# Forget gates inside V, spatial mixing two tiles behind its projection, bfloat16 prefix sums: one transformer layer on 8 cores

## The diff under test

The forget gates' matmuls are issued behind V tiles 15, 19 and 27 in place of behind all of V, with the operations of ScalarE and VectorE placed to match. Spatial mixing of tile i comes behind the projection of tile i + 2; that of the last two tiles comes behind the first four of the gate units' groups, which use PSUM banks 4 to 7 first. The prefix sums read bfloat16 operands: a strict triangle and the 0, 1 choice matrix. The first dense weights are requested once the first x tile has landed.

```diff
--- before.py
+++ after.py
@@ -69,7 +69,7 @@
         ones_bf = cv(c, 256, BF16); c += 256
         ident_f = cv(c, 512); c += 512
         triU_f = cv(c, 512); c += 512
-        triS_f = cv(c, 512); c += 512
+        triS_bf = cv(c, 256, BF16); c += 256
         ones_f = cv(c, 512); c += 512
         iota_f = cv(c, 512); c += 512
         bgT = cv(c, 128); c += 128
@@ -152,7 +152,7 @@
         Lg = cv(TR, 1152).rearrange("p (i n) -> p i n", i=8)
         posm = cv(TR + 1280, 1024).rearrange("p (i n) -> p i n", i=8)
         gate = cv(TR + 2304, 1024).rearrange("p (i n) -> p i n", i=8)
-        Mm = cv(TR + 3328, 1024).rearrange("p (i n) -> p i n", i=8)
+        Mm = cv(TR + 3328, 512, BF16).rearrange("p (i n) -> p i n", i=8)
         rc = [TR + 6400 + 32 * i for i in range(11)]
         r_gmax, r_gsum, r_pg, r_m1, r_m2, r_d, r_ed, r_den, r_w1, r_g1, r_g2 = [cv(o, 32) for o in rc]
         r_goh, r_gsh, r_pen = [cv(TR + 6752 + 128 * i, 128).rearrange("p (i g) -> p i g", i=8) for i in range(3)]
@@ -322,6 +322,8 @@
             e.dma_start(out=wf, in_=wfF_d.rearrange("p (k n) -> p k n", k=16)).then_inc(s_wf, 16)
             for u in range(ND):
 
+                if u == 0:
+                    e.wait_ge(s_xs[0], 16)
                 if u == 1:
                     e.wait_ge(s_xn, 8)
                 if u == 2:
@@ -437,25 +439,27 @@
                 for k in range(16):
                     t = e.matmul(ps[:, n % 4, :], hTs(k, (n % 16) * 128, 128), w3[:, k, :], start=(k == 0), stop=(k == 15))
                 t.then_inc(s_vmm, 1)
-
-            e.wait_ge(s_wf, 16)
-            for i in range(16):
-                for k in range(16):
-                    t = e.matmul(ps[:, 7, i * 8:(i + 1) * 8], hTs(k, i * 128, 128), wf[:, k, :], start=(k == 0), stop=(k == 15))
-            t.then_inc(s_f, 1)
-            e.wait_ge(s_fa, 2)
-            e.wait_ge(s_qln, 32)
-            for i in range(16):
-                t = e.matmul(ps[:, 5, i * 8:(i + 1) * 8], ones_f, spt[:, i * 8:(i + 1) * 8], start=True, stop=True)
-            t.then_inc(s_f, 1)
-            for i in range(16):
-                t = e.matmul(ps[:, 6, i * 8:(i + 1) * 8], triU_f, spt[:, i * 8:(i + 1) * 8], start=True, stop=True)
-            t.then_inc(s_f, 1)
-            e.wait_ge(s_fd, 24)
-            psO = psf(4, 2)
-            for i in range(8):
-                t = e.transpose(psO[0:16, i * 128:(i + 1) * 128], Xhl[:, i, :], ident_f)
-            t.then_inc(s_f, 1)
+                if n == 15:
+                    e.wait_ge(s_wf, 16)
+                    for i in range(16):
+                        for k in range(16):
+                            t = e.matmul(ps[:, 7, i * 8:(i + 1) * 8], hTs(k, i * 128, 128), wf[:, k, :], start=(k == 0), stop=(k == 15))
+                    t.then_inc(s_f, 1)
+                if n == 19:
+                    e.wait_ge(s_fa, 2)
+                    e.wait_ge(s_qln, 32)
+                    for i in range(16):
+                        t = e.matmul(ps[:, 5, i * 8:(i + 1) * 8], ones_f, spt[:, i * 8:(i + 1) * 8], start=True, stop=True)
+                    t.then_inc(s_f, 1)
+                    for i in range(16):
+                        t = e.matmul(ps[:, 6, i * 8:(i + 1) * 8], triU_f, spt[:, i * 8:(i + 1) * 8], start=True, stop=True)
+                    t.then_inc(s_f, 1)
+                if n == 27:
+                    e.wait_ge(s_fd, 24)
+                    psO = psf(4, 2)
+                    for i in range(8):
+                        t = e.transpose(psO[0:16, i * 128:(i + 1) * 128], Xhl[:, i, :], ident_f)
+                    t.then_inc(s_f, 1)
 
             for m in range(32, 48):
                 n = m - 32
@@ -549,10 +553,7 @@
                         t = e.matmul(ps[:, 4 + 2 * (i % 2) + blk, :], hTo[:, k, i * 128:(i + 1) * 128], w3[:, k, :], start=(k == 0), stop=(k == 15))
                 t.then_inc(s_vp, 1)
 
-            vproj(0)
-            for i in range(8):
-                if i < 7:
-                    vproj(i + 1)
+            def spatial(i):
                 e.wait_ge(s_vl, 3 * (i + 1))
                 if i == 0:
                     e.wait_ge(s_ug, 16)
@@ -564,22 +565,33 @@
                     t = e.matmul(psX[:, g * 128:(g + 1) * 128], vn[:, i, g * 128:(g + 1) * 128], wsTm[:, g, :], start=True, stop=True)
                 t.then_inc(s_sp, 1)
 
+
+            vproj(0)
+            vproj(1)
+            for i in range(6):
+                vproj(i + 2)
+                spatial(i)
+
             for n in range(4):
                 for q in range(16):
                     w3, s_w, v = w16(U_G + 3 * n + q // 8)
                     if q % 8 == 0:
                         e.wait_ge(s_w, v)
                     if n == 0 and q < 8:
-                        if q == 0:
-                            e.wait_ge(s_spb, 8)
-                            e.wait_ge(s_vg, 8)
+                        if q == 4:
+                            spatial(6)
+                            spatial(7)
+                        if q < 4:
+                            e.wait_ge(s_vg, 7 + q // 2)
+                        else:
+                            e.wait_ge(s_spb, 7 + (q - 4) // 2)
                     elif q >= 8:
                         e.wait_ge(s_sga, 16 * n + q - 7)
                     else:
                         e.wait_ge(s_m1, 16 * (n - 1) + 8 + q + 1)
                     cc, tg = (q % 8) // 2, q % 2
                     for k in range(16):
-                        t = e.matmul(ps[:, q % 8, :], w3[:, k, cc * 128:(cc + 1) * 128], hTo[:, k, tg * 512:(tg + 1) * 512], start=(k == 0), stop=(k == 15))
+                        t = e.matmul(ps[:, (q + 4) % 8, :], w3[:, k, cc * 128:(cc + 1) * 128], hTo[:, k, tg * 512:(tg + 1) * 512], start=(k == 0), stop=(k == 15))
                     t.then_inc(s_sig, 1)
                 w3, s_w, v = w16(U_G + 3 * n + 2)
                 e.wait_ge(s_w, v)
@@ -594,7 +606,7 @@
                         else:
                             e.wait_ge(s_m1, 16 * n + 2 * q + r - 7)
                         for k in range(8):
-                            t = e.matmul(ps[:, b, :], w3[:, 8 * r + k, cc * 128:(cc + 1) * 128], (uT if r == 0 else oT)[:, k, tg * 512:(tg + 1) * 512], start=(k == 0), stop=(k == 7))
+                            t = e.matmul(ps[:, (b + 4) % 8, :], w3[:, 8 * r + k, cc * 128:(cc + 1) * 128], (uT if r == 0 else oT)[:, k, tg * 512:(tg + 1) * 512], start=(k == 0), stop=(k == 7))
                         t.then_inc(s_pj, 1)
 
             def out_unit(n, i):
@@ -647,7 +659,7 @@
             e.wait_ge(s_rd, 21)
             for i in range(8):
                 for i2 in range(i + 1):
-                    t = e.matmul(ps[:, 6, i * 32:(i + 1) * 32], (triS_f if i2 == i else ones_f), Mm[:, i2, :], start=(i2 == 0), stop=(i2 == i))
+                    t = e.matmul(ps[:, 6, i * 32:(i + 1) * 32], (triS_bf if i2 == i else ones_bf), Mm[:, i2, :], start=(i2 == 0), stop=(i2 == i))
             t.then_inc(s_pos, 1)
 
 
@@ -808,12 +820,14 @@
             for n in range(1, 32, 2):
                 e.wait_ge(s_vmm, n + 1)
                 e.activation(out=Vv[:, n % 16, (n // 16) * 4:(n // 16 + 1) * 4, 0:128], in_=ps[:, n % 4, :].rearrange("p (h d) -> p h d", h=4), func=AF.Copy).then_inc(s_va, 1)
-            e.wait_ge(s_fd, 1)
-            e.activation(out=fz, in_=fz, func=AF.Exp, scale=-1.0).then_inc(s_fa, 1)
-            e.wait_ge(s_fa, 1)
-            e.activation(out=spt, in_=fz, func=AF.Ln, bias=onec).then_inc(s_fa, 1)
-            e.wait_ge(s_fd, 24)
-            e.activation(out=Eq, in_=Xo[:, 32:64], func=AF.Exp, scale=SCALE).then_inc(s_fa, 1)
+                if n == 15:
+                    e.wait_ge(s_fd, 1)
+                    e.activation(out=fz, in_=fz, func=AF.Exp, scale=-1.0).then_inc(s_fa, 1)
+                    e.wait_ge(s_fa, 1)
+                    e.activation(out=spt, in_=fz, func=AF.Ln, bias=onec).then_inc(s_fa, 1)
+                if n == 29:
+                    e.wait_ge(s_fd, 24)
+                    e.activation(out=Eq, in_=Xo[:, 32:64], func=AF.Exp, scale=SCALE).then_inc(s_fa, 1)
             for m in range(32, 48):
                 qk_act(m, m % 4)
             e.wait_ge(s_fd, 29)
@@ -848,15 +862,14 @@
             for n in range(4):
                 for q in range(16):
                     e.wait_ge(s_sig, 16 * n + q + 1)
-                    if q == 0:
-                        if n == 0:
-                            e.wait_ge(s_vl, 24)
-                            e.wait_ge(s_vr, 8)
-                        elif n >= 2:
-                            e.wait_ge(s_mx, 8 * (n - 1))
+                    if n == 0 and q == 8:
+                        e.wait_ge(s_vl, 24)
+                        e.wait_ge(s_vr, 8)
+                    if n >= 2 and q == 0:
+                        e.wait_ge(s_mx, 8 * (n - 1))
                     dst = (sgS if q < 8 else sgF)[n % 2]
                     bcol = n * 4 + (q % 8) // 2 + (16 if q >= 8 else 0)
```

(66 more changed lines are left out.)

## What the kernel has to compute

```python
def chunked_sgu(u, v, ln_g, ln_b, w_s, b_s):
    B, S, _ = u.shape
    nc = S // CHUNK                       # CHUNK = 128
    v = layer_norm(v, ln_g, ln_b)
    vg = v.reshape(B, nc, CHUNK, SGU_GROUPS, SGU_GROUP_DIM)
    causal = jnp.tril(jnp.ones((CHUNK, CHUNK), dtype=bool))
    w = jnp.where(causal[None], w_s, jnp.zeros_like(w_s))
    s = jnp.einsum('gts,bcsgd->bctgd', w, vg) + b_s.T[None, None, :, :, None]
    return u * s.reshape(B, S, SGU_WIDTH)

def forgetting_attention(q, k, v, f_logit, q_g, k_g):
    q = rms_norm(q, q_g); k = rms_norm(k, k_g)
    c = jnp.cumsum(jax.nn.log_sigmoid(f_logit.astype(jnp.float32)), axis=1)
    # per query block: softmax of q.k * scale + c_q - c_k, causal, times v
    ...

def reference(x, ...):
    h = rms_norm(x, norm1_g[l])
    z = h @ w_in[l]                       # u, v, q, k, va, f_logit, gates
    u = jax.nn.gelu(z[..., OFF_U:OFF_V])
    v = jax.nn.gelu(z[..., OFF_V:OFF_Q])
    ...
    f_logit = z[..., OFF_F:OFF_GATE] + b_forget[l]
    gates = jax.nn.sigmoid(z[..., OFF_GATE:] + b_gate[l])
    y_sgu = chunked_sgu(u, v, ...) @ w_proj_sgu[l]
    y_fox = forgetting_attention(q, k, va, f_logit, ...) @ w_proj_fox[l]
    x = x + (g_sgu * y_sgu + g_fox * y_fox) @ w_out[l]
    h2 = rms_norm(x, norm2_g[l])
    # 32 experts in 4 groups, top 2 of the best group: silu(x Wg) * (x Wu) @ Wd
    return x + hierarchical_moe(h2, ...)
```

## Baseline

| | us |
|---|---|
| device time, median of 3 runs | 2348.06 (2347.76 to 2508.61) |
| the profiled execution | 2351.95 |
| its span, slowest core (0); the other cores | 2350.4; 2296.9 to 2348.3 |
| TensorE busy, share of the span | 1956.9, 83% |
| VectorE, ScalarE busy | 725.6, 471.9 |

### Profiler output for the unedited kernel

One profiled execution on the slowest core, in us unless ns is written; L12 is line 12 of the kernel. 1 busy time (PEld: TensorE's weight loads), 2 busy tenths in 40 slices (PEclk: granted clock), 3 DMA queues, 4 the chain that ended last, 5 costly groups with the idle time before them and its releaser, 6 DMA issues.

```text
span 2350.4 us, 32580 instructions; the slowest of 8 cores (2296.9 to 2350.4 us)
## 1 busy us (share of the span) xinstructions
PE 1956.9 (83%) x12962; PEld 1081.4 (46%) x13120; DVE 725.6 (31%) x1220; ACT 471.9 (20%) x718; POOL 294.6 (13%) x559
## 2 busy tenths in 40 slices
PE   3799989879879999999962688797979888796976
PEld 2344454654334444445751444454444545453542
DVE  3521012211632022123431144252524344252523
ACT  4742004872321111101200001101010101101010
POOL 0000001000001000000100112112121212112120
PEclk9999979999989999999866899899989999898998
DMA  8879979994976988777299998989898998989795
GB/s 226 184 94 125 117 99 118 125 110 81 117 117 111 136 122 126 114 193 135 37 116 127 185 199 170 201 178 207 166 206 167 217 210 169 202 173 208 164 209 202
DMA packets 80212, 362.24 MB, mean 154 GB/s; under 512 B 10464, under 2 KB 10592, under 8 KB 73696
## 3 DMA queue, kind: packets, MB, share of 16 engines
q0 software_dynamic: 73440, 321.98, 81.7%
q1 hardware_dynamic: 6624, 38.16, 4.8%
HBM read 607.60 MB, written 74.45 MB: 290 GB/s over the span
## 4 chain that ended last, share of the span: by engine, by line
PE 63%; DMA 23%; issue 4%; DVE 3%; ACT 3%; another core or an unknown queue 2%; POOL 1%; DVEq 0%; ACTq 0%; POOLq 0%; SPq 0%
DMA arena<-wx 16%; PE ps L582 9%; PE ps L747 9%; DMA arena<-wb 6%; PE ps L612 5%; PE ps L597 5%; PE ps L438 5%; PE ps L732 4%; PE ps L419 4%; PE ps L703 4%; PE ps L685 3%; PE ps L471 2%; PE ps L534 2%; PE ps L506 2%
## 5 line engine op out<-in xcount | busy, mean ns | idle before, releaser
L703 PE MATMUL ps<-arena 128*128 128x512 bf16 x1016 | 283.8, 436 | 176.7 <-DMA arena<-wx 132.6
L703 PEld LDWEIGHTS ps<-arena 128*128 128x128 bf16 x1024 | 104.2, 107 | 351.6 <-issue 271.1
L354 POOL DMA_DIRECT2D arena<-wx x258 | 137.7, 547 | 909.5 <-PE ps L703 439.8
L685 PE MATMUL ps<-arena 128*128 128x128 bf16 x4096 | 240.4, 219 | 1.2 <-issue 1.1
L685 PEld LDWEIGHTS ps<-arena 128*128 128x128 bf16 x4096 | 232.4, 98 | 1.6 <-issue 1.6
L747 PE MATMUL ps<-arena 128*128 128x512 bf16 x1008 | 221.9, 379 | 13.0 <-DVE arena L1173 11.8
L582 PE MATMUL ps<-arena 128*128 128x512 bf16 x1002 | 222.8, 382 | 4.1 <-DVE arena L1043 2.8
L1179 DVE TENSOR_TENSOR arena<-arena,ps 128x1024 f32<-128x1024 f32 x128 | 156.3, 1221 | 78.6 <-PE ps L747 78.3
L732 PE MATMUL ps<-arena 128*128 128x512 bf16 x480 | 125.9, 421 | 53.9 <-DMA arena<-wx 47.2
L747 PEld LDWEIGHTS ps<-arena 128*128 128x128 bf16 x1024 | 99.2, 98 | 135.8 <-issue 39.9
L582 PEld LDWEIGHTS ps<-arena 128*128 128x128 bf16 x1024 | 100.7, 98 | 125.6 <-issue 6.5
(11 more groups left out here) (176 smaller groups left out, 1982.6 us busy)
## 6 DMA issues: line engine op xcount, KB each, us to landing
arena<-wx POOLq DMA_DIRECT2D x258, 512.0 KB, 21.0
wb<-wx POOLq DMA_DIRECT2D x63, 1024.0 KB, 24.6
arena<-wb POOLq DMA_DIRECT2D x126, 512.0 KB, 25.1
arena<-wd POOLq DMA_DIRECT2D x104, 512.0 KB, 13.6
arena<-xo SPq DMA_DIRECT2D x16, 1024.0 KB, 13.1
arena<-xp SPq DMA_DIRECT2D x8, 1024.0 KB, 13.4
out<-arena SPq DMA_DIRECT2D x8, 1024.0 KB, 3.9
arena<-g1B SPq DMA_DIRECT2D x1, 1024.0 KB, 9.4
```

What stands on the lines that cost most here:

```text
L354: e.dma_start(out=dst[:, q * 2048:(q + 1) * 2048], in_=src[:, q * 2048:(q + 1) * 2048]).then_inc(s_w8[w8slot(j)], 16)
L685: t = e.matmul(psG[:, cc * 128:(cc + 1) * 128], h2[:, j, c_ * 128:(c_ + 1) * 128], Sm[:, j, :], start=(j == 0), stop=(j == 7))
L703: t = e.matmul(ps[:, bank, :], XeT[ex % 2][:, c_, :], w3[:, k, :], start=(c_ == 0), stop=(c_ == 15))
```

## Forecast, written ahead of the run

The prediction took TensorE to bound the kernel up to the router, and weight waits in the expert stage. Its terms, 7 + 17 + 1 + 1 = 26 us off 2348 us, gave 2322 us, range 2303 to 2340 us.

## Measured

New time over old: 0.9898, so faster.

The kernel takes 2325.85 us (median of 4 runs, 2319.96 to 2327.11) against 2349.05 us before: a ratio of 0.9898, 95% interval 0.9876 to 0.9920, or 19 to 29 us less. The profiled execution is its fastest run, 2319.96 us, with a span of 2318.2 us on its slowest core (2). Executions of one kernel fall into a faster and a slower state, in which the cores of one half of the chip get a lower clock; ratios and means here compare runs in the faster one, and where a profile fell into the slower, only the other cores are read.

The account below looks back on a forecast made before the run.

Parts of the forecast that it names:

- 17 us: Spatial mixing: four gate groups of 3.45 us fill the tail, a few waits remain; 17 us off.
- VectorE's end would not move: Spatial unit: VectorE sets the pace, about 9.5 us a tile; its order is unchanged, so its last tile ends when it did.
- the 7 us that it left standing: Spatial mixing: a few waits of about 7 us in all remain, above all ahead of the last tile.
- 7 us predicted: Forget gates inside V: the last two waits go and the 6.97 us float32 groups shorten; 7 us off, 4 to 12.
- a little: V tiles behind the forget gates' float32 groups: they pay a little for the clock; no separate size given.
- as forecast (1 us): Prefix sums: TensorE soon waits 40.4 us for queued expert weights, so what ends earlier waits longer; 1 us counted.
- the 11.5 us that the prediction put on them: Prefix sums themselves, before any later wait: 15.54 us become about 4.
- What was gained ahead of the output projection: Expert loads start on the output projection's progress, so gains ahead of it should last to the end; no separate size.
- The start was forecast at 1 us: Kernel start: weights wait for the first x tile, but the same bytes must land before the first projection; 1 us.
- one way to no gain: V and expert stage: float32 groups lower the clock three times, DMA saturation takes the rest; 2350 us; 0.03 for over 2% slower.
- the prediction's picture of the expert stage: Expert stage: TensorE mostly waits for weights, whereas up to the router TensorE bounds the kernel; no size given.
- The prediction had put 4 us: Prefix sums in bfloat16: 15.54 us become about 4 us.

## Afterwards

### Why the prediction was right, and which term was off

The forecast was 2322 us, within 2303 to 2340 us; the kernel takes 2325.85 us against 2349.05 us before, a ratio of 0.9898 (0.9876 to 0.9920). Sums of stages are means of the 8 cores in one profiled run of each kernel.

**The main cause is the gate groups moved into the tail of the spatial unit.** A gate group is 16 matmuls of the gate units, which need nothing of the spatial unit. VectorE needs about 9.5 us a tile in the spatial unit and TensorE about 7.35 us where it does not wait; before, TensorE waited 20.1 us ahead of the mixing and 2.8 us ahead of the gate units. With the whole spatial part alone the kernel was at 0.9908 (0.9876 to 0.9939) of the time, and the spatial unit with the first gate units 17.8 us shorter. With the mixing two tiles behind its projection, but no gate group moved, it was at 0.9992 (0.9954 to 1.0030), and the waits summed to 19.6 and 2.8 us: they had only gathered at the end, 8.87 and 8.48 us ahead of the last two tiles. So it is the independent work put there, four groups of 3.45 us, that turns the order into time; the groups without the new order were not tried. The prediction said 17 us, and that VectorE's end would not move: VectorE ended 86.3 us after the stage's start before and 85.9 us after. Its terms do not quite give its 17 us, as 22.9 us of waits less the 7 us that it left standing are 15.9; the waits fell to 6.4 us.

**The forget gates were over-sized: 7 us predicted, 3.7 us measured** from the first V matmul to the first Q matmul (140.4 to 136.7 us; 4.4 us with this part alone, mean of cores 4 to 7). This is the step that missed. The waits on ScalarE and VectorE went, as argued, and on core 2 the first float32 group fell from 6.97 to 4.36 us. But its successor stayed at 6.97 us there, and the price on the V tiles was more than "a little". The groups themselves fell from 29.5 to 21.1 us, 8.4 us less; V's 512 matmuls rose from 110.9 to 115.6 us, 4.7 us more, and on core 2 the tiles behind the groups began at a granted clock of 0.58 and 0.63. The difference is the 3.7 us. Q won another 1.1 us; its first 6 us ran at 1.00, and at 0.92 before.

**By the whole time the same part was worth more than its stages.** With the forget gates alone the kernel was at 0.9950 (0.9914 to 0.9986), an estimated 12 us (3 to 20), and the mean span of the cores fell by 9.6 us, where V and Q hold 5.5. No run shows where the rest comes from. The spatial part alone took 16.2 us off the mean span, and the prefix sums alone left it where it was (0.9 us more). So the sum came out close partly by luck: the forget gates' 7 us were too much for the stretch that they were worked out for, and too little for the time.

**The prefix sums gave nothing to the end that can be told from noise, as forecast (1 us).** They shrank even more than the 11.5 us that the prediction put on them: the stage fell by 14.4 us. With this part alone, expert 0 up to expert 1's first weights grew by the same 14.4 us, and the kernel stood at 1.0004 (0.9970 to 1.0039). The cause is what is queued ahead of these weights: ten copies that convert expert weights to bfloat16. In the kernel before, core 0, GpSimd issued the ten copies and then, 62 us later, expert 1's first two loads:

```profile
1162.78 4.96 POOL L357 DMA_DIRECT2D wb<-wx  x10
1228.82 1.11 POOL L354 DMA_DIRECT2D arena<-wx  x2 [61.09 <-PE ps L703]
```

The tenth copy landed at 1278.1 us, 111.0 us after its issue, and the first load at 1281.5 us, 52.7 us after its own. With the bfloat16 sums alone, core 3, the loads were issued sooner, 51.8 us behind the tenth copy. That copy took as long as before, 110.8 us from its issue to 1272.1 us, and the first load again landed just behind it, at 1275.0 us. On all 8 cores of all six kernels that keep the ten copies, the first load landed 2.7 to 5.2 us behind the tenth copy. With the ten copies left out, it landed 5.2 to 7.4 us after its issue, the weights came in time either way (28.9 and 28.8 us from expert 0 to expert 1), and the bfloat16 sums took the average span of the cores from 2309.7 to 2294.3 us.

That the later load does not pass the earlier copies in this trace agrees with the Trainium skill, "DMA: Bandwidth & Descriptors", section "Two DMAs through the same engine are not ordered": within one queue of one DMA engine, descriptors start in order.

In the whole change the stage of expert 0 grew by 11.0 us, not 14.4. From the output projection's start to expert 1's first weights it took 265.2 us, against 266.6 to 268.7 us in the kernel before and the three others that keep the ten copies and were read on all cores, one of them with bfloat16 sums. So 1 to 3 us may have been won there, or it is spread; one profile a side cannot tell.

**What was gained ahead of the output projection lasted.** The expert loads start on that projection's progress, so they move with it. The spatial part alone shows it: 17.8 us off its stages, and an estimated 22 us (14 to 29) off the time.

**The start was forecast at 1 us and shows none.** The first dense weights were made to wait for the first x tile; V began at 202.2 us before and 202.6 us after. This part was not run alone.

The prediction named one way to no gain: small float32 groups pull the clock down three times, and a saturated DMA takes the rest. It was half right: the clock did fall at two of the three places where small groups now stand, but it cost 4.7 us of V, and the gain of the spatial unit lasted. The profiles also show attention 5.4 us shorter. Kernels whose attention and everything before it are unchanged had 113.5 to 117.6 us there against 112.2 us, so this may be spread; it is not settled. And the prediction's picture of the expert stage, in which TensorE mostly waits for weights, is too strong: on core 0 of the kernel before such waits hold 222 of 1135 us.

### What to carry to other kernels

When an engine waits on another's pace in a stage, as TensorE did on VectorE here, more distance between producer and consumer may only move the wait; ask what independent work can be put where it gathers, and whether its buffers are free. Before costing a stage made shorter, look at what ends the next long wait: if that is a transfer with others queued ahead of it, the gain may be gone until these are moved. And small matmuls put inside a dense stage cost twice, once for themselves and once for the clock that the dense ones behind them get: here 4.7 us for 21.1 us of small work.

### What the runs showed of the hardware

- The prefix sums' 36 matmuls of 32 columns took 72 instructions and 15.54 us in float32, and 36 instructions and 1.12 us in bfloat16, both at a granted clock of 0.50 (1.2 GHz): 216 ns against 31 ns an instruction, and 14 times in all. The prediction had put 4 us. In float32 the columns did not set this pace: the forget gates' sums, with 8 columns and at the same 0.50, took 6.97 us for 32 instructions, 218 ns each. The weight loads of 128 columns took as long as the matmuls: in the trace of the kernel before, 72 float32 loads took 15.43 us, and after, 36 bfloat16 loads took 1.05 us:

```profile
1194.79 15.43 PEld L650 LDWEIGHTS ps<-arena 128*128 128x128 f32 x72 [9.96 <-issue]
```

```profile
1168.83 1.05 PEld L662 LDWEIGHTS ps<-arena 128*128 128x128 bf16 x36 [9.95 <-issue]
```

- The Trainium skill, "TensorE: Matmul & The Clock Gate", section "Weight-path perf modes — Fast Weight Load (FWL) and DoubleRow", says that loads of 128 weights go by a faster path unless the type is float32. The traces agree that the bfloat16 loads are the faster ones, at 29 ns against 214 ns a load; how much of that is the path, they do not tell.
- The granted clock fell here while TensorE was busy: in the float32 sums put between V tiles it was 0.65 with no pause in 12 us, and the 128 dense matmuls behind them took 30.40 us in place of 27.7.
- The ten copies landed 8.6 to 9.5 us apart by core of the kernel before, each reading 2 MB of float32 and writing 1 MB of bfloat16 in device memory. They kept TensorE from expert 1's weights for 34.7 us on average, at a DMA share of 0.98 over that stretch on core 0. Without them that wait was gone, and the rest of the expert stage took 1075 us in place of 1056 us; the kernel was at 0.9918 (0.9889 to 0.9947) of the time. Converting these ten ahead cost more than it gave, since the next expert's weights stood behind them.
